# Output projection of a two-layer trunk: the first two column groups interleaved, and the last quarter of its input transposed without TensorE

## The chip, the cores and the metric

The kernel runs on one core of a Trainium2 chip. The metric is the device time of one execution in microseconds (us), as the median of several. Beside it stands one profiled execution, from which all rows below come.

## The reference, cut to what matters

Two layers run one after the other on 256 positions of width 2048. Each layer computes a large input projection, four token mixers, four gated branch projections, and then the part that is changed here:

```python
    for b, yb_ in enumerate((ya, yb, yc, yd)):
        term = gates[:, :, b] * jnp.einsum('bsw,wd->bsd', yb_, w_branch[b])
        merged = term if merged is None else merged + term
    out = rmsnorm(jnp.einsum('bsd,de->bse', merged, w_out), post_g)
    return x + out
```

`merged` is 256 x 2048 and `w_out` is 2048 x 2048. To multiply them, TensorE needs `merged` transposed, with its 2048 columns on the partitions.

## The kernel before, in words

**Products in three terms.** Every float32 factor is split into a high part that TensorE takes and the low rest. A product is hi x hi + hi x lo + lo x hi, so each tile costs three matmuls (lines L1571, L1572, L1573).

**Weight chunks.** All weights stream through a ring of four slots (`SLOTS = 4`), a chunk of 256 rows by 512 columns (512 KB) at a time. One chunk passes four hands. SyncE (SP) issues its load into `raw` (L386). ScalarE (ACT) rounds it into `w_hi` (L599). VectorE (DVE) subtracts and writes `w_lo` (L956). TensorE (PE) runs 12 matmuls on it: 2 row blocks of 128, 2 tiles of 128 positions, 3 terms. The slots give the rules of the ring: the load of chunk j waits until `w_lo` of chunk j-4 is written, and ACT's split of chunk j waits until PE has done chunk j-4. Each engine follows an order that is written out by hand, and waits on semaphores.

**The output projection.** It is cut into four groups of 512 columns of `w_out`, each of eight chunks (`NG = 4`, `CPG = 8`), which begin at chunk number `OUT0`. In what follows o0 to o31 are these 32 chunks in the order in which PE takes them. Before the change, o0 to o7 are group 0, o8 to o15 group 1, and so on. Chunk c of a group multiplies rows 256c to 256c+255 of the transposed `merged`, so chunks 0 and 1 need its first quarter, 2 and 3 its second, 4 and 5 its third, 6 and 7 its last. A quarter is ready when ACT has written its high part and DVE its low part into `lhs`; the steps are called M0 to M3.

**Two ways to transpose a quarter.** The first three quarters (M0, M1, M2) go without PE. DVE transposes 32 x 32 blocks (`blocks_turned`, L1012, steps mt0 to mt2), SP moves the blocks to their places with 16 DMAs (`move`, L330), and ACT (`merged_hi`, L630) and DVE (`merged_lo`, L1020) split the result. The 16 DMAs stand in SP's own queue, two ahead of each of eight weight loads. The last quarter cannot begin before the last merge (of branch gate 15, L1387 and L1391) is done. It is transposed on PE: eight transposes of 128 x 128 (`turn_heads`, L1587) stand between o2 and o3, then ACT (`turned_hi`, L613) and DVE (`turned_lo`, L993) split it out of PSUM. Right after it, ACT computes a square root (L894), which loads another activation table.

**The drains.** When a group is complete, ACT takes squares of its two banks (L901, L903) and DVE multiplies it by the norm's weights (L1503, L1505). Groups 0 and 1 use PSUM banks 0 and 1, and 2 and 3. Group 2 takes banks 0 and 1 again, so it waits for group 0's drain.

Of the kernel before, what the change touches and what calls it, by code (L numbers as in the profile page):

```python
# [7 lines left out]
F32 = mybir.dt.float32  # L8
# [3 lines left out]
ALU = mybir.AluOpType  # L12
# [28 lines left out]
for _name, _w in (("a_u", 512), ("a_v", 512), ("a_z", 512), ("b_cq", 512), ("b_ckv", 256), ("b_kr", 64),  # L41
# [7 lines left out]
KC = 2  # L49
# [24 lines left out]
DR_OUT = DR_GATE + GATES  # L74
DRAINS = DR_OUT + NG
PAIRS = 2
SEAM = [(g, c) for g in range(2) for c in range(2)] + [(g, c) for g in range(2) for c in range(2, CPG)]

GELU_C, GELU_S = 0.044715, float(np.sqrt(2.0 / np.pi))


PE_STEPS = (["A2", "B3k", "B3q", "B4", "B6",
             "C2", "C3", "C4", "C5", "D2", "C7", "D3", "D6a", "D6b", "M3", "out3"])
# [4 lines left out]
DVE_STEPS = (["rn", "garg", "A1", "gelu", "vn", "zA", "Bn", "Bt", "A2", "yAt", "B1", "yA", "zB", "ikn", "B4max",  # L88
              "pbt", "iqt", "zC", "zD", "B6", "yBt", "cqt", "C3", "sel0", "C4", "sel1", "yB", "C5max", "dt", "pct", "D2max", "C7", "yCt",
              "zr0", "pt0", "yC", "D3max", "zr1", "pt1", "D6a", "D6b", "yD", "mt0", "mt1", "mt2", "M0", "M1", "M2", "M3"] +  # L90
             [f"og{n}" for n in range(3)] + ["mp"])
POOL_STEPS = ["kr", "q", "c", "d"]
HEADS = [f"hT{b}" for b in range(8)]
# [23 lines left out]
def trunk(nc, x, x_t, w_in, a_ln_g, a_w_t, b_q_norm_g, b_kv_norm_g, b_w_uq, b_w_ukv,  # L117
          c_ik_norm_g, d_sinks, w_branch, w_out, post_norm_g, tables, masks, out):
    with ExitStack() as ctx:
# [3 lines left out]
        def sem(name):  # L123
            return ctx.enter_context(nc.semaphore(name))
# [57 lines left out]
        m0_moved = sem("m0_moved")  # L182
        m1_moved = sem("m1_moved")
        m2_moved = sem("m2_moved")
        p0_moved = sem("p0_moved")
        p1_moved = sem("p1_moved")
        n_moved = sem("n_moved")
# [111 lines left out]
        def in_rows(ap):  # L299

            return ap.rearrange("p (i c) -> p i c", c=NW)
# [8 lines left out]
        m0_blocks, m0_turned = in_rows(proj[:, 1, 0:1024]), in_rows(proj[:, 0, 2048:3072])  # L310
        m1_blocks, m1_turned = in_rows(proj[:, 1, 1024:2048]), in_rows(proj[:, 0, 3072:4096])
        m2_blocks, m2_turned = in_rows(proj[:, 1, 2048:3072]), in_rows(proj[:, 0, 4096:5120])
        p0_blocks, p0_turned = in_rows(proj[:, 1, 0:1024]), in_rows(probT[:, 0:1024])
        p1_blocks, p1_turned = in_rows(proj[:, 1, 0:2048]), in_rows(probT)
        n_blocks, n_turned = in_rows(wide[:, 1, 0:1536]), in_rows(wide[:, 0, 0:1536])
# [5 lines left out]
        def _(sp):  # L321

            def move(dst, src, i, moved):

                a = i // 2
                p = slice(32 * a, 32 * (a + 1))
                blocks = src[p].rearrange("p i (kt b s) -> p i kt b s", b=4, s=32)
                for b in (2 * (i % 2), 2 * (i % 2) + 1):
                    to = dst[32 * b:32 * (b + 1)].rearrange("p i (kt a s) -> p i kt a s", a=4, s=32)
                    sp.dma_start(to[:, :, :, a], blocks[:, :, :, b]).then_inc(moved, 16)  # L330

            def moves(l, j):
# [31 lines left out]
                if GATE0 + 15 * CG + 7 <= j < GATE0 + 15 * CG + 7 + 8:  # L364
                    sp.wait_ge(dve_s.sem, dve_s.at(l, "mt2"))
                    move(m2_turned, m2_blocks, j - (GATE0 + 15 * CG + 7), m2_moved)
                if GATE0 + 7 * CG + 13 <= j < GATE0 + 7 * CG + 13 + 8:
                    sp.wait_ge(dve_s.sem, dve_s.at(l, "pt0"))
                    move(p0_turned, p0_blocks, j - (GATE0 + 7 * CG + 13), p0_moved)
# [32 lines left out]
            for l in range(DEPTH):  # L402
# [46 lines left out]
                                load_residual(sp, out if l > 0 else x, n)  # L449
                            load(l, j, src)  # L450

                for g in range(NG):
                    for c in range(CPG):
                        load(l, OUT0 + c + g * CPG, of(w_out, l, KC * c, KC, g * NW, NW))

            for t in range(TT):
                for n in range(NG):
# [133 lines left out]
        def _(act):  # L591
# [18 lines left out]
            def turned_hi(l, name, b, dst, scale=1.0, last=True):  # L610

                act.wait_ge(pe_s.sem, pe_s.at(l, name))
                ins = act.activation(dst, bank(b), ACT.Copy, scale=scale)  # L613
                if last:
                    ins.then_inc(*act_s.did(name))

            def moved_hi(l, name, moved, src, buf, scale):

# [41 lines left out]
            for l in range(DEPTH):  # L660
# [227 lines left out]
                last.then_inc(act_drained, 1)  # L888
                splits(l, j, j + 4)
                merged_hi(l, 2, m2_moved, m2_turned, GATE0 + (GATES - 1) * CG + 5)  # L890
                splits(l, j + 4, j + 5)
                for i in range(2):
                    turned_hi(l, "M3", 6 + i, lhs[:, 0, 12 + 2 * i:14 + 2 * i].rearrange("p k s -> p (k s)"), last=(i == 1))
                act.activation(root[:, 0:1], ss[:, 0, 0:1], ACT.Sqrt)  # L894
                splits(l, j + 5, j + 8)

                def out_squares(n):

                    act.wait_ge(mm_done, l * CHUNKS + OUT0 + (n + 1) * CPG + SLOTS)
# [36 lines left out]
        def _(dve):  # L936
# [54 lines left out]
            def turned_lo(l, name, b, dst, hi, scale=1.0, last=True):  # L991

                ins = dve.scalar_tensor_tensor(out=dst, in0=bank(b), scalar=scale, in1=hi.bitcast(F32),  # L993
                                               op0=ALU.mult, op1=ALU.subtract)
                if last:
                    ins.then_inc(*dve_s.did(name))

            def both(buf, i, k):
                return (buf[:, i, k:k + 2].rearrange("p k s -> p (k s)"))
# [92 lines left out]
            for l in range(DEPTH):  # L1092
# [395 lines left out]
                splits(l, j, j + 2)  # L1488
                merge(GATES - 1, lambda: splits(l, j + 2, j + 3))
                splits(l, j + 3, j + 4)  # L1490
                merged_lo(l, 2, m2_turned)
                splits(l, j + 4, j + 5)
                dve.wait_ge(act_s.sem, act_s.at(l, "M3"))
                for i in range(2):
                    turned_lo(l, "M3", 6 + i, both(lhs, 1, 12 + 2 * i), both(lhs, 0, 12 + 2 * i), last=(i == 1))
                splits(l, j + 5, j + 8)

                def out_drain(n):

                    dve.wait_ge(mm_done, l * CHUNKS + OUT0 + (n + 1) * CPG + SLOTS)  # L1500
# [6 lines left out]
                for n in range(1, NG):  # L1507
                    j = OUT0 + n * CPG
                    splits(l, j, j + 4)
                    out_drain(n - 1)  # L1510
                    splits(l, j + 4, j + 8)

                def tile_rms(t):

# [45 lines left out]
        def _(pe):  # L1560
# [98 lines left out]
            for l in range(DEPTH):  # L1659
# [233 lines left out]
                    chunks(l, j + CPG, yT[:, b % 2], NW, 2, 0, CPB, CPB)  # L1893

                seen(dve_s, "M1")
                for n in range(NG):
                    if n == 0:
                        pe.wait_ge(act_drained, l * DR_OUT + DR_OUT + PAIRS)
                    elif n == 1:
                        pe.wait_ge(dve_drained, l * DRAINS + DR_OUT + PAIRS)  # L1900
                    else:
                        seen(act_s, f"sq{n - 2}1")
                        pe.wait_ge(dve_drained, l * DRAINS + DR_OUT + n - 1 + PAIRS)
                    j = OUT0 + n * CPG
                    b0 = (0, 2, 0, 6)[n]
                    if n == 0:
# [8 lines left out]
                    elif n < NG - 1:  # L1915
# [74 lines left out]
```

## Time and profile before

| | |
|---|---|
| median of 3 runs | 1664.13 us (1664.1 to 1664.16) |
| the profiled execution's own time | 1665.31 us |
| its span, first to last instruction | 1663.5 us |
| PE busy | 1652.7 us (99%) |
| weight loads of PE (PEld) busy | 1375.4 us (83%) |
| DVE busy | 1052.8 us (63%) |
| ACT busy | 775.8 us (47%) |
| HBM read | 318.07 MB |

The profiled execution took 1.8 us more than its span, and 1.2 us more than the median of the unprofiled runs. Engines other than PE have free time on the whole; what they wait for is mostly PE, or each other along the four hands of a chunk.

### The profile page before, as it was taken

The page shows a single profiled execution, that of the slowest core. Times are in us where ns is not written, and L with a number is a line of the kernel's source. Part 1 is how long each engine was busy: PE and PEld are TensorE (multiplying, and loading weights), DVE is VectorE, ACT ScalarE, POOL GpSimd, SP SyncE. Part 2 cuts the span into 40 slices and gives each one's busy share as a digit, 9 for nine tenths or more (in the row PEclk, how much of TensorE's full clock was granted, in tenths as well). Part 3 has the DMA queues.
Part 4 walks back from the last instruction along what each step waited for, and adds up shares of the span by engine and source line. Part 5 has one row for each costly group of instructions (what it writes and reads, how often), then busy time and mean ns, then how long its engine had stood idle before and what let it go on. Part 6 is the DMA issues. An engine that isn't in the chain of part 4 may idle for free.

```text
span 1663.5 us, 20160 instructions
## 1 busy us (share of the span) xinstructions
PE 1652.7 (99%) x7676; PEld 1375.4 (83%) x7676; DVE 1052.8 (63%) x1324; ACT 775.8 (47%) x991; POOL 184.2 (11%) x223
## 2 busy tenths in 40 slices
PE   9999999999999999999999999999999999999997
PEld 7888888888888888888888888888888888888886
DVE  6458657777566555565574595676775665555654
ACT  7444444444444444445454544444454454444543
POOL 1000118520000000000010001294200000000000
PEclk9999999999999999999999999999999999999999
DMA  9765875876967867776586659668669677668663
GB/s 340 218 192 169 210 219 157 209 204 182 231 172 199 233 211 231 216 210 201 176 260 192 195 163 229 202 166 217 175 197 239 172 215 211 213 215 237 191 211 131
DMA packets 313889, 341.45 MB, mean 205 GB/s; under 512 B 156672, under 2 KB 207104, under 8 KB 313536
## 3 DMA queue, kind: packets, MB, share of 16 engines
q1 hardware_dynamic: 311776, 333.38, 69.9%
q0 software_dynamic: 1728, 6.50, 1.4%
q8 instruction: 60, 0.98, 0.2%
q14 instruction: 37, 0.30, 0.1%
q10 hardware_dynamic: 288, 0.28, 0.1%
HBM read 318.07 MB, written 4.19 MB: 194 GB/s over the span
## 4 chain that ended last, share of the span: by engine, by line
PE 99%; DMA 1%; DVE 0%; ACT 0%; DVEq 0%; SPq 0%; issue 0%
PE ps L1571 31%; PE ps L1572 31%; PE ps L1573 31%; PE ps L1615 1%; DMA raw<-in_w_in_dram 1%; PE ps L1638 1%; PE ps L1587 1%; PE ps L1932 0%; PE ps L1930 0%; PE ps L1931 0%; PE ps L1832 0%; PE ps L1651 0%; PE ps L1768 0%; PE ps L1767 0%; PE ps L1766 0%; PE ps L1670 0%
## 5 line engine op out<-in xcount | busy, mean ns | idle before, releaser
L956 DVE TENSOR_TENSOR w_lo<-raw,w_hi 128x1024 fp32r<-128x1024 f32 (+1 forms) x573 | 712.6, 1254 | 542.5 <-ACT w_hi L599 540.6
L599 ACT ACTIVATE w_hi<-raw 128x1024 fp32r<-128x1024 f32 (+1 forms) x583 | 612.7, 1056 | 781.8 <-PE ps L1573 658.4
L1571 PE MATMUL ps<-w_hi,lhs 128*128 128x512 f32 (+1 forms) x1988 | 774.2, 389 | 0.7 <-DVE w_lo L956 0.7
L1572 PE MATMUL ps<-w_lo,lhs 128*128 128x512 f32 (+1 forms) x1988 | 770.9, 388 | 0.0
L1573 PE MATMUL ps<-w_hi,lhs 128*128 128x512 f32 (+1 forms) x1988 | 770.8, 388 | 0.0
L1571 PEld LDWEIGHTS ps<-w_hi,lhs 128*128 128x128 f32 x1988 | 373.1, 188 | 78.6 <-issue 3.6
L1573 PEld LDWEIGHTS ps<-w_hi,lhs 128*128 128x128 f32 x1988 | 373.1, 188 | 75.4
L1572 PEld LDWEIGHTS ps<-w_lo,lhs 128*128 128x128 f32 x1988 | 373.2, 188 | 74.0
L1571 PE MATMUL ps<-w_hi,yT 128*128 128x512 f32 (+1 forms) x280 | 107.2, 383 | 0.0
L1572 PE MATMUL ps<-w_lo,yT 128*128 128x512 f32 (+1 forms) x280 | 107.2, 383 | 0.0
L1573 PE MATMUL ps<-w_hi,yT 128*128 128x512 f32 (+1 forms) x280 | 107.2, 383 | 0.0
L483 POOL TENSOR_TENSOR tmp<-proj,tabs 128x512 f32<-128x512 f32 (+2 forms) x28 | 28.5, 1018 | 336.8 <-DVE proj L1255 266.8
L1573 PEld LDWEIGHTS ps<-w_hi,yT 128*128 128x128 f32 x280 | 52.6, 188 | 10.3
L1571 PEld LDWEIGHTS ps<-w_hi,yT 128*128 128x128 f32 x280 | 52.6, 188 | 10.2
L1572 PEld LDWEIGHTS ps<-w_lo,yT 128*128 128x128 f32 x280 | 52.6, 188 | 10.2
L587 POOL DMA_DIRECT2D proj<-in_post_norm_g_dram x2 | 1.2, 577 | 422.6 <-DVE yT L1460 422.6
L813 ACT ACTIVATE gate<-ps,rn_half 128x512 f32<-128x512 f32 x60 | 37.5, 677 | 0.0
L583 POOL TENSOR_TENSOR w_lo<-raw,w_hi 128x1024 fp32r<-128x1024 f32 x10 | 24.0, 2399 | 120.2 <-ACT w_hi L599 101.6
L1387 DVE SCALAR_TENSOR_TENSOR gate<-gate,ps 128x512 f32<-128x512 f32 x48 | 30.7, 681 | 1.8 <-PE ps L1573 1.8
L638 ACT ACTIVATE area<-ps,nmx 128x128 f32<-128x128 f32 (+2 forms) x64 | 25.1, 416 | 11.8 <-DVE nmx L1329 11.8
L507 POOL DMA_DIRECT2D out_dram<-wide x4 | 2.9, 725 | 249.0 <-DVE wide L1085 249.0
L1391 DVE TENSOR_TENSOR wide<-wide,gate 128x1024 f32<-128x1024 f32 x24 | 29.4, 1226 | 0.8
(198 smaller groups left out, 862.1 us busy)
## 6 DMA issues: line engine op xcount, KB each, us to landing
raw<-in_w_in_dram SPq DMA_DIRECT2D x256, 512.0 KB, 4.8
raw<-in_w_in_dram SPq DMA_DIRECT2D x191, 502.0 KB, 4.5
raw<-in_w_branch_dram SPq DMA_DIRECT2D x64, 512.0 KB, 4.4
raw<-in_w_out_dram SPq DMA_DIRECT2D x64, 512.0 KB, 4.6
raw<-in_b_w_uq_dram SPq DMA_DIRECT2D x6, 512.0 KB, 5.7
proj<-proj SPq DMA_DIRECT2D x96, 32.0 KB, 3.5
wide<-in_x_dram SPq DMA_DIRECT2D x4, 512.0 KB, 7.2
raw<-in_b_w_ukv_dram SPq DMA_DIRECT2D x4, 512.0 KB, 4.8
```

Of the source, the lines that this page charges most:

```text
L483: pool.tensor_tensor(a, src, c4, ALU.mult)
L583: pool.tensor_tensor(wslot(w_lo, s, n), wslot(raw, s, n), wslot(w_hi, s, n).bitcast(F32), ALU.subtract).then_inc(pool_lo, 1)
L599: act.activation(wslot(w_hi, s, n), wslot(raw, s, n), ACT.Copy).then_inc(hi_done, 1)
L638: last = act.activation(prob[:, at + h * width + first:at + (h + 1) * width], bank(b, a + first, width - first), ACT.Exp, bias=nmx[:, t, h ...
L813: last = act.activation(gate[:, t], bank(t), ACT.Tanh, scale=rn_half[:, t:t + 1])
L956: dve.tensor_tensor(wslot(w_lo, s, n), wslot(raw, s, n), wslot(w_hi, s, n).bitcast(F32), ALU.subtract).then_inc(lo_done, 1)
L1387: last = dve.scalar_tensor_tensor(out=dst, in0=gate[:, t], scalar=1.0, in1=bank(2 + t), op0=ALU.add, op1=ALU.mult)
L1391: last = dve.tensor_tensor(cols, cols, gate[:], ALU.add)
L1571: pe.matmul(o, hi, wh[:, k], start=a, stop=False)
L1572: pe.matmul(o, hi, wl[:, k], start=False, stop=False)
L1573: mm = pe.matmul(o, lo, wh[:, k], start=False, stop=z)
L1587: return pe.transpose(ps[0:n, b, col:col + P], src, ident)
```

## The change

Three things change in both layers.

- The chunks of groups 0 and 1 share their time. PE takes chunks 0 to 5 of group 0, chunks 0 to 5 of group 1, then chunks 6 and 7 of group 0, then 6 and 7 of group 1. So o6 is now the first chunk of group 1, and the last quarter of `merged` is wanted at o12 instead of o6. A table `OUT` holds the order for SP and PE.
- The last quarter goes the way of the other three: DVE transposes blocks (new step mt3), SP moves them with 16 DMAs, ACT and DVE split them from SBUF. PE's eight transposes and the two helpers that split out of PSUM are gone.
- These 16 DMAs stand in SP's queue as four ahead of each of four weight loads, o6 to o9. The drains of groups 0 and 1 stand two chunks apart, at the ends of o13 and o15.

```diff
+OUT = ([(n, c) for n in range(2) for c in range(6)] + [(n, c) for n in range(2) for c in range(6, CPG)] +
+       [(n, c) for n in range(2, NG) for c in range(CPG)])
+OUT_END = [max(i for i, (m, _) in enumerate(OUT) if m == n) for n in range(NG)]
...
+        m3_blocks, m3_turned = m0_blocks, m0_turned
...
+                if OUT0 + 6 <= j < OUT0 + 6 + 4:
+                    sp.wait_ge(dve_s.sem, dve_s.at(l, "mt3"))
+                    for i in range(2):
+                        move(m3_turned, m3_blocks, 2 * (j - (OUT0 + 6)) + i, m3_moved)
...
-                for g in range(NG):
-                    for c in range(CPG):
-                        load(l, OUT0 + c + g * CPG, of(w_out, l, KC * c, KC, g * NW, NW))
+                for i, (n, c) in enumerate(OUT):
+                    load(l, OUT0 + i, of(w_out, l, KC * c, KC, n * NW, NW))
...
-                splits(l, j + 4, j + 5)
-                for i in range(2):
-                    turned_hi(l, "M3", 6 + i, lhs[:, 0, 12 + 2 * i:14 + 2 * i].rearrange("p k s -> p (k s)"), last=(i == 1))
+                splits(l, j + 4, j + 10)
+                merged_hi(l, 3, m3_moved, m3_turned, GATE0 + (GATES - 1) * CG + 7)
                 act.activation(root[:, 0:1], ss[:, 0, 0:1], ACT.Sqrt)
-                splits(l, j + 5, j + 8)
...
-                for n in range(1, NG):
-                    j = OUT0 + n * CPG
-                    splits(l, j, j + 4)
-                    out_squares(n - 1)
-                    splits(l, j + 4, j + 8)
+                splits(l, j + 10, j + 18)
+                out_squares(0)
+                splits(l, j + 18, j + 20)
+                out_squares(1)
+                splits(l, j + 20, j + 28)
+                out_squares(2)
+                splits(l, j + 28, j + 32)
...
+                dve.wait_ge(dve_drained, l * DRAINS + DR_OUT + PAIRS)
+                blocks_turned(m3_blocks, wide[:, :, 3 * NW:4 * NW]).then_inc(*dve_s.did("mt3"))
                 merged_lo(l, 2, m2_turned)
-                splits(l, j + 4, j + 5)
-                dve.wait_ge(act_s.sem, act_s.at(l, "M3"))
-                for i in range(2):
-                    turned_lo(l, "M3", 6 + i, both(lhs, 1, 12 + 2 * i), both(lhs, 0, 12 + 2 * i), last=(i == 1))
-                splits(l, j + 5, j + 8)
+                splits(l, j + 4, j + 10)
+                merged_lo(l, 3, m3_turned)
...
+                for i, (n, c) in enumerate(OUT):
+                    if n > 1:
+                        break
+                    if (n, c) == (0, 4):
+                        seen(dve_s, "M2")
+                    if (n, c) == (1, 0):
+                        pe.wait_ge(dve_drained, l * DRAINS + DR_OUT + PAIRS)
+                    if (n, c) == (0, 6):
+                        seen(dve_s, "M3")
+                    chunk(l, OUT0 + i, OUT0 + i, lhs, KC * c, KC, NW, 2 * n, c == 0, c == CPG - 1)
...
-                        chunks(l, j, lhs, NW, b0, 0, 3)
-                        pe.wait_ge(dve_drained, l * DRAINS + DR_OUT + PAIRS)
-                        turn_heads(6, wide[:, :, 3 * NW:4 * NW], 4).then_inc(*pe_s.did("M3"))
-                        chunks(l, j, lhs, NW, b0, 3, 4)
-                        seen(dve_s, "M2")
-                        chunks(l, j, lhs, NW, b0, 4, 6)
-                        seen(dve_s, "M3")
-                        chunks(l, j, lhs, NW, b0, 6, CPG)
```

The program lists of the two kernels show where rows moved. First SP's queue in layer 0, from the load of o3 on (`raw<-in_w_out_dram`), before the change:

```order
L330 DMA proj<-proj 32x8x32 [waits dve_steps,lo_done]
L330 DMA proj<-proj 32x8x32
L386 DMA raw<-in_w_out_dram 128x2x512
L386 DMA raw<-in_w_out_dram 128x2x512 [waits lo_done] x27
L386 DMA raw<-in_w_in_dram 128x2x502 [waits lo_done] x66
```

The same place of the changed kernel, where L335 is the line of the moves and L395 that of the loads:

```order
L335 DMA proj<-proj 32x8x32 [waits dve_steps,lo_done]
L335 DMA proj<-proj 32x8x32
L395 DMA raw<-in_w_out_dram 128x2x512
L395 DMA raw<-in_w_out_dram 128x2x512 [waits lo_done]
L335 DMA proj<-proj 32x8x32 [waits dve_steps,lo_done]
L335 DMA proj<-proj 32x8x32 x3
L395 DMA raw<-in_w_out_dram 128x2x512
L335 DMA proj<-proj 32x8x32 [waits dve_steps,lo_done]
L335 DMA proj<-proj 32x8x32 x3
L395 DMA raw<-in_w_out_dram 128x2x512
```

The pair of moves at the top is the last of the third quarter, ahead of o4's load. Behind o5's load, which has none, each of the loads of o6 to o9 (two of the four are shown) now stands behind four moves, the first of which waits for DVE's step mt3.

Then ACT's queue in layer 0 before the change, from M2 on (`w_hi<-raw` are splits of chunks, the first of them o4's):

```order
L630 ACTIVATE lhs<-proj 128x512 [waits mm_done,m2_moved]
L630 ACTIVATE lhs<-proj 128x512
L599 ACTIVATE w_hi<-raw 128x1024 [waits mm_done,raw_loaded1]
L613 ACTIVATE lhs<-ps 128x512 [waits pe_steps] x2
L894 ACT_TABLE_LOAD
L894 ACTIVATE root<-ss 128x1
L599 ACTIVATE w_hi<-raw 128x1024 [waits mm_done,raw_loaded2]
L599 ACTIVATE w_hi<-raw 128x1024 [waits mm_done,raw_loaded3]
```

And with the change:

```order
L599 ACTIVATE w_hi<-raw 128x1024 [waits mm_done,raw_loaded1]
L599 ACTIVATE w_hi<-raw 128x1024 [waits mm_done,raw_loaded2]
L599 ACTIVATE w_hi<-raw 128x1024 [waits mm_done,raw_loaded3]
L599 ACTIVATE w_hi<-raw 128x1024 [waits mm_done,raw_loaded0]
L599 ACTIVATE w_hi<-raw 128x1024 [waits mm_done,raw_loaded1]
L599 ACTIVATE w_hi<-raw 128x1024 [waits mm_done,raw_loaded2]
L631 ACTIVATE lhs<-proj 128x512 [waits mm_done,m3_moved]
L631 ACTIVATE lhs<-proj 128x512
L894 ACT_TABLE_LOAD
L894 ACTIVATE root<-ss 128x1
L599 ACTIVATE w_hi<-raw 128x1024 [waits mm_done,raw_loaded3]
```

The last quarter's high part, the table load and the square root stood between the splits of o4 and o5; they now stand between those of o9 and o10.

## Rows read from the trace of the kernel before

**Rows 1.** The page's chain of work that ended last, shares by engine.

```profile
PE 99%; DMA 1%; DVE 0%; ACT 0%; DVEq 0%; SPq 0%; issue 0%
```

**Rows 2.** All waits of PE: who waited for whom, us in total, times, longest.

```profile
PE ps L1658 <- DVE sel L1089: 1.2, 1, 1.2
PE ps L1571 <- DVE w_lo L956: 0.7, 1, 0.7
```

**Rows 3.** Timeline of PE around the transposes: start, duration, engine, line, tile, count.

```profile
741.00 0.39 PE L1571 MATMUL ps<-w_hi,lhs 128*128 128x512 f32 x1
...
749.16 1.03 PE L1587 MATMUL ps<-tabs,wide 128*128 128x128 f32 x8
...
750.27 0.40 PE L1572 MATMUL ps<-w_lo,lhs 128*128 128x512 f32 x1
...
1574.72 1.03 PE L1587 MATMUL ps<-tabs,wide 128*128 128x128 f32 x8
```

**Rows 4.** Timeline of DVE: block transposes of M2's quarter, then layer 0's output part.

```profile
718.87 1.30 DVE L1012 STREAM_TRANSPOSE proj<-wide 128x512 f32<-128x512 f32 x2
...
744.87 1.22 DVE L956 TENSOR_TENSOR w_lo<-raw,w_hi 128x1024 fp32r<-128x1024 f32 x1
746.00 1.29 DVE L1020 TENSOR_TENSOR lhs<-proj,lhs 128x512 fp32r<-128x512 f32 x2
```

**Rows 5.** Timeline of SP's queue: a load, two moves, the next load.

```profile
733.07 0.64 SPq L386 DMA_DIRECT2D raw<-in_w_out_dram  x1
733.82 1.24 SPq L330 DMA_DIRECT2D proj<-proj  x2
735.10 0.60 SPq L386 DMA_DIRECT2D raw<-in_w_out_dram  x1
```

**Rows 6.** Single lines in stretches with moves: issue in ns, least, median, longest.

```profile
L330 SPq DMA_DIRECT2D proj<-proj x16: 591/610/1517, 666.9 to 684.4; - x16
...
L386 SPq DMA_DIRECT2D raw<-in_w_out_dram x5: 602/605/1397, 727.6 to 740.5; - x5
...
L330 SPq DMA_DIRECT2D proj<-proj x16: 591/598/612, 1545.8 to 1565.4; - x16
```

**Rows 7.** Weight loads in three stretches, each with its time from issue to landing.

```profile
L386 SPq DMA_DIRECT2D raw<-in_w_out_dram x1: 368/368/368, 755.1 to 755.1; - x1
...
DMA to landing us min/median/max: 3.6/3.6/3.6
...
L386 SPq DMA_DIRECT2D raw<-in_w_out_dram x1: 602/602/602, 740.5 to 740.5; - x1
...
DMA to landing us min/median/max: 4.3/4.3/4.3
...
L386 SPq DMA_DIRECT2D raw<-in_w_in_dram x5: 626/695/722, 563.4 to 573.7; - x5
...
DMA to landing us min/median/max: 4.5/5.1/5.5
```

**Rows 8.** Timeline of ACT: M2's high part, table load, square root, splits.

```profile
742.22 1.14 ACT L630 ACTIVATE lhs<-proj 128x512 fp32r<-128x512 f32 x2
...
751.34 1.28 ACT L894 ACT_TABLE_LOAD   x1
752.63 0.20 ACT L894 ACTIVATE root<-ss 128x1 f32<-128x1 f32 x1
752.74 4.07 ACT L599 ACTIVATE w_hi<-raw 128x1024 fp32r<-128x1024 f32 x4
```

**Rows 9.** Timeline of ACT at the drain of group 0.

```profile
763.91 1.06 ACT L599 ACTIVATE w_hi<-raw 128x1024 fp32r<-128x1024 f32 x1 [0.92 <-PE ps L1573]
...
767.36 0.19 ACT L903 ACTIVATION_READ_ACCUMULATOR gate<-ps 128x1 f32 x1
```

**Rows 10.** PE's only wait between chunks, and the windows row (PEclk is granted clock).

```profile
15.25 0.46 PE L1571 MATMUL ps<-w_hi,lhs 128*128 128x502 f32 x1 [0.74 <-DVE w_lo L956]
...
14.00:16.00 2.00, 1.26 (x6) 0.77 (x5) 1.98 (x4) 1.82 (x4) 0.00 (x0) 1.00 1.05 378
```

More of the change, by code:

```diff
@@ L82 @@
 PE_STEPS = (["A2", "B3k", "B3q", "B4", "B6",
-             "C2", "C3", "C4", "C5", "D2", "C7", "D3", "D6a", "D6b", "M3", "out3"])
+             "C2", "C3", "C4", "C5", "D2", "C7", "D3", "D6a", "D6b", "out3"])
 ACT_STEPS = (["ss", "gsq", "gelu", "zA", "B1", "zB", "yA", "B3k", "B3q", "B4", "zC", "zD",
@@ L89 @@
               "pbt", "iqt", "zC", "zD", "B6", "yBt", "cqt", "C3", "sel0", "C4", "sel1", "yB", "C5max", "dt", "pct", "D2max", "C7", "yCt",
-              "zr0", "pt0", "yC", "D3max", "zr1", "pt1", "D6a", "D6b", "yD", "mt0", "mt1", "mt2", "M0", "M1", "M2", "M3"] +
+              "zr0", "pt0", "yC", "D3max", "zr1", "pt1", "D6a", "D6b", "yD", "mt0", "mt1", "mt2", "M0", "M1", "mt3", "M2", "M3"] +
              [f"og{n}" for n in range(3)] + ["mp"])
@@ L184, in trunk @@
         m2_moved = sem("m2_moved")
+        m3_moved = sem("m3_moved")
         p0_moved = sem("p0_moved")
@@ L608, in drain @@
                 act.activation(dst, bank((q % 2) * 2, 0, dst.shape[-1]), ACT.Copy, scale=scale).then_inc(act_drained, 1)
[L610 to L615, printed above, removed]
             def moved_hi(l, name, moved, src, buf, scale):
@@ L890, in _ @@
                 merged_hi(l, 2, m2_moved, m2_turned, GATE0 + (GATES - 1) * CG + 5)
-                splits(l, j + 4, j + 5)
-                for i in range(2):
-                    turned_hi(l, "M3", 6 + i, lhs[:, 0, 12 + 2 * i:14 + 2 * i].rearrange("p k s -> p (k s)"), last=(i == 1))
+                splits(l, j + 4, j + 10)
+                merged_hi(l, 3, m3_moved, m3_turned, GATE0 + (GATES - 1) * CG + 7)
                 act.activation(root[:, 0:1], ss[:, 0, 0:1], ACT.Sqrt)
-                splits(l, j + 5, j + 8)
                 def out_squares(n):
-                    act.wait_ge(mm_done, l * CHUNKS + OUT0 + (n + 1) * CPG + SLOTS)
+                    if n > 0:
+                        act.wait_ge(act_s.sem, act_s.at(l, f"sq{n - 1}1"))
+                    act.wait_ge(mm_done, l * CHUNKS + OUT0 + OUT_END[n] + 1 + SLOTS)
                     b0 = (n % 2) * 2
@@ L989, in mean_square @@
                                                 ALU.mult, ALU.add, dst)
[L991 to L996, printed above, removed]
             def both(buf, i, k):
@@ L1490, in _ @@
                 splits(l, j + 3, j + 4)
+                dve.wait_ge(dve_drained, l * DRAINS + DR_OUT + PAIRS)
+                blocks_turned(m3_blocks, wide[:, :, 3 * NW:4 * NW]).then_inc(*dve_s.did("mt3"))
                 merged_lo(l, 2, m2_turned)
-                splits(l, j + 4, j + 5)
-                dve.wait_ge(act_s.sem, act_s.at(l, "M3"))
-                for i in range(2):
-                    turned_lo(l, "M3", 6 + i, both(lhs, 1, 12 + 2 * i), both(lhs, 0, 12 + 2 * i), last=(i == 1))
-                splits(l, j + 5, j + 8)
+                splits(l, j + 4, j + 10)
+                merged_lo(l, 3, m3_turned)
                 def out_drain(n):
-                    dve.wait_ge(mm_done, l * CHUNKS + OUT0 + (n + 1) * CPG + SLOTS)
+                    dve.wait_ge(mm_done, l * CHUNKS + OUT0 + OUT_END[n] + 1 + SLOTS)
                     dve.wait_ge(post_loaded, l * 16 + 16)
@@ L1505, in out_drain @@
                     dve.tensor_tensor(wide[:, 0, c], bank(b0), post_g[:, c], ALU.mult).then_inc(dve_drained, 1)
[L1507 to L1511, printed above, removed]
+                splits(l, j + 10, j + 18)
+                out_drain(0)
+                splits(l, j + 18, j + 20)
+                out_drain(1)
+                splits(l, j + 20, j + 28)
+                out_drain(2)
+                splits(l, j + 28, j + 32)
                 def tile_rms(t):
@@ L1895, in _ @@
                 seen(dve_s, "M1")
[L1896 to L1899, printed above, removed]
-                        pe.wait_ge(dve_drained, l * DRAINS + DR_OUT + PAIRS)
-                    else:
-                        seen(act_s, f"sq{n - 2}1")
-                        pe.wait_ge(dve_drained, l * DRAINS + DR_OUT + n - 1 + PAIRS)
+                pe.wait_ge(act_drained, l * DR_OUT + DR_OUT + PAIRS)
+                for i, (n, c) in enumerate(OUT):
[4 more added lines that the diff above has]
+                    if (n, c) == (1, 0):
+                        pe.wait_ge(dve_drained, l * DRAINS + DR_OUT + PAIRS)
+                    if (n, c) == (0, 6):
+                        seen(dve_s, "M3")
+                    chunk(l, OUT0 + i, OUT0 + i, lhs, KC * c, KC, NW, 2 * n, c == 0, c == CPG - 1)
+                for n in range(2, NG):
+                    seen(act_s, f"sq{n - 2}1")
+                    pe.wait_ge(dve_drained, l * DRAINS + DR_OUT + n - 1 + PAIRS)
                     j = OUT0 + n * CPG
                     b0 = (0, 2, 0, 6)[n]
-                    if n == 0:
-                        chunks(l, j, lhs, NW, b0, 0, 3)
-                        pe.wait_ge(dve_drained, l * DRAINS + DR_OUT + PAIRS)
-                        turn_heads(6, wide[:, :, 3 * NW:4 * NW], 4).then_inc(*pe_s.did("M3"))
-                        chunks(l, j, lhs, NW, b0, 3, 4)
-                        seen(dve_s, "M2")
-                        chunks(l, j, lhs, NW, b0, 4, 6)
-                        seen(dve_s, "M3")
-                        chunks(l, j, lhs, NW, b0, 6, CPG)
-                    elif n < NG - 1:
+                    if n < NG - 1:
                         chunks(l, j, lhs, NW, b0, 0, CPG)
```

## The prediction

> **What bounds the kernel now.** I read the page's chain of work first: 99% of it is PE [rows 1]. Then the list of PE's waits: over the whole execution it waits twice, 1.2 us before its first matmul and 0.7 us once between chunks, 1.9 us in all [rows 2]. So nothing can be gained by shortening a wait; time falls only if PE has less to do, and it rises with every wait that the change makes. The timeline of PE around the transposes gives the beat: three chunks take 749.16 - 741.00 = 8.16 us, so a chunk takes 2.72 us and a matmul 0.227 us [rows 3]. The timelines of DVE, SP and ACT, and the landings of loads, then tell how early a chunk's weights are ready, which the change alters.
>
> **The gain: no transposes on PE.** Without them, o3's first matmul would start at 749.16 and its second at 749.39; the second started at 750.27 [rows 3]. That is 0.88 us, and layer 1 has the same eight transposes of the same length [rows 3]. Two layers: 1.76 us. This part is certain, since PE has nothing else to wait for there. Matmuls and weight loads of the 32 chunks stay as many as they were; only their order differs.
>
> **What moves on DVE.** Two block transposes of 128 x 512 take 1.30 us [rows 4]. They stand behind the low part of o3 and ahead of M2's, so they run from 746.00 to 747.30, where M2's low part started before [rows 4]. M2's low part (1.29 us) then ends near 748.6 and o4's low part (1.22 us) near 749.8. Without transposes PE wants both at 741.00 + 4 x 2.72 = 751.88. The delay costs nothing while these 2.1 us last; beyond them each tenth is a tenth of the end.
>
> **What moves on SP: here the cost arises.** The load of o6 and the four moves before it now wait for mt3, so SP resumes near 747.4 (a tenth for the hand-over, an estimate). From the start of a pair of moves to the load behind it is 735.10 - 733.82 = 1.28 us, so four moves hold a load back by 2.56 us. Behind a load of 0.60 us SP needs about 0.1 us more [rows 5]. The loads of o6 to o9 thus follow each other in 0.70 + 2.56 = 3.26 us, while PE eats a chunk in 2.72. They start at 749.96, 753.22, 756.48 and 759.74. Nothing but SP's own queue holds them in this stretch, so each delay there reaches o9 in full.
>
> **Landing.** Nothing before shows four moves per load. The lower bound is a load without moves after a pause, 3.6 us. The upper bound is the stretch with two moves of 64 KB per load, the same bytes as four of 32 KB, where loads come every 2.72 us: 5.1 us. A load behind two moves after a pause took 4.3 us [rows 7]. I take 4.4: the bytes of the upper bound, but 0.54 us more room per load, which is nearer to the pause.
>
> The Trainium skill (DMA: Bandwidth & Descriptors, section on the anatomy of one DMA) gives a transfer a fixed 2.0 us and the rest at 436 GB/s, fitted on the GpSimd path. For 512 KB that makes 3.2 us, an estimate. By it the whole change would come out 0.6 us faster, long issues left out. The trace disagrees: even the lone load took 3.6 us.
>
> **From landing to PE.** ACT's split takes 1.06 us [rows 9] and DVE's 1.22 us [rows 4], about 2.3 us together. With 4.4 us, the loads land at 754.4, 757.6, 760.9 and 764.1, and the chunks are ready at 756.7, 759.9, 763.2 and 766.4. PE wants o6 at 757.3, o7 at 760.0, o8 at 762.8, o9 at 765.5. So o6 and o7 come just in time, o8 is 0.4 late, and PE has lost 0.9 us by o9.
>
> **What moves on ACT: the worst chunk is o10.** Its load has no moves and is early enough. But between the splits of o9 and o10 ACT now has M3's high part (1.14 us, as M2's), the table load (1.28) and the square root (0.20) [rows 8]. From o9's landing to o10's low part: 1.06 + 1.14 + 1.28 + 0.20 + 1.05 + 1.22 = 5.95, less about 0.1 because ACT starts one instruction before the last ends (752.74 against 752.63 + 0.20 [rows 8]): 5.85 us. So o10 is ready at 764.14 + 5.85 = 769.99; PE wants it at 741.00 + 10 x 2.72 = 768.20. It is 1.79 us late, which contains the earlier 0.9. Before the change the same table load stood right after the transposes, at 751.34, with PE two chunks of weights ahead. From o11 on the splits are back to back and gain on PE, which needs 2.72 us a chunk.
>
> **What stays hidden.** The last move is issued near 759.1; even with a load's 5.1 us it lands at 764.2, before ACT comes to M3 at 765.1. M3's low part follows by 767.6, and o12 wants it at 773.64 or later. Group 0's drain took from 763.91 to 767.55, 3.64 us [rows 9]. Group 2 now starts two chunks, 5.44 us, after group 0's end, so 1.8 us are left. Group 1's banks are not wanted again in this part.
>
> **Long issues.** In stretches with moves, one issue out of a burst often takes far longer than 0.60 us: 1.52 and 1.40 in two of the bursts for the first three quarters, none over 0.61 in another [rows 6]. Of these six bursts (three a layer), four have one or more of 1.15 us or longer. The extra is 0.55 to 0.92 us; I take 0.75 each, for 4 in 6 of the two new bursts: 1.0 us for both layers, and 0 to 1.84 as bounds.
>
> **The sum.** Per layer 1.79 late less 0.88 saved is 0.91; two layers 1.8; with long issues 2.8 us. The profiled execution would take 1665.31 + 2.8 = 1668.1 us. It lies 1.2 us above the median of the other runs, which I expect again, so the median would be 1664.13 + 2.8 = 1666.9 us, 0.17% more. About 0.2% (3.3 us) is what a measurement of this kernel can tell from no change, so this counts as no change, though near its edge.
>
> **Rivals.**
> - *Slower by over 0.2%.* The same burst on SP, but with PE's loss at 2.55 us or more per layer (0.88 + 3.33 / 2). Landings of 5.1 us lose 1.79 + 0.7 = 2.49 us by themselves, and 4.4 us with a long issue in each layer loses 2.54: either is the edge, any more of one or both passes it. With 5.1 us and long issues of 0.75 in both layers: 2 x (2.49 + 0.75 - 0.88) = 4.7 us, 1668.8. For it speak the four bursts in six; against it, that loads have 3.26 us here.
> - *All hidden.* If loads landed within 2.6 us of issue, nothing would be late and the change would bring its 1.76 us: 1662.4. Against it speaks the lone load's 3.6 us, with which a layer still loses 0.99 and the total is +0.2 us.
> - *The clock falls in the new waits.* At half the clock a chunk takes at most 2 x 2.72, so one slow chunk in each layer adds up to 5.4 us: 1672.3. Against it: PE's one wait between chunks, 0.74 us, stands in a stretch with granted clock 1.00 throughout [rows 10], that is at 2.4 GHz; the new waits are as short. The Trainium skill (TensorE: Matmul & The Clock Gate, part 1) has an idle array go down to half its clock; by that rule the trace agrees only so far that a wait of this length does not do it.
> - *Faster by over 0.2%.* It would need 3.3 us; the transposes are 1.76 and PE has no other idle time.
>
> **How the numbers follow.** The forecast, PE waiting on o8 to o10 with a net loss of up to 3.3 us: 0.56, its own range 1664.3 (landings of 3.6, no long issue) to 1667.4. Slower by landings or long issues: 0.33. Hidden, or nearly: 0.06. Clock: 0.03. Faster: 0.02. So faster 0.02, same 0.56 + 0.06 = 0.62, slower 0.33 + 0.03 = 0.36. The range for 8 in 10 goes from 1663.0, part of the way to the hidden case, to 1669.2, which is 5.1 us landings with the longest extra in both layers: 2 x (2.49 + 0.92 - 0.88) = 5.1 us.
>
> **What would show it.** In the profile after: no PE transposes from `wide` between o2 and o3; four moves before each of four loads, 3.2 to 3.4 us from load to load; landings of 4 to 5 us there; a new entry among PE's waits, on `w_lo`, of 1 to 3 us in each layer, the longest share of it at o10 right behind the table load. The prediction is wrong if PE has no such wait (then the splits run further ahead than I think), if it waits for M3 or at group 2 instead, or if loads overtake the beat because moves issue faster in fours than in pairs.

## The result, and the profile after

| | before | after |
|---|---|---|
| median | 1664.13 us (13 runs) | 1667.57 us (13 runs) |
| lowest to highest | 1663.75 to 1664.52 | 1665.9 to 1669.46 |
| profiled execution, its span | 1665.31, 1663.5 | 1668.43, 1666.6 |

The changed kernel takes 1.002 times as long [1.0013 to 1.0027], 3.44 us more. 1666.9 us was forecast, 2.8 more. The runs of the changed kernel lie 3.6 us apart, those of before 0.8.

All waits of PE in the changed kernel, from the list of waits (us in total, times, longest), to be held against [rows 2]:

```profile
PE ps L1568 <- DVE w_lo L959: 4.9, 7, 1.5
PE ps L1655 <- DVE sel L1085: 1.2, 1, 1.2
```

Seven waits on `w_lo` stand where one stood. One of them is the old one near the start; the other six are in the timeline of PE, with the first matmuls of both output parts and the last matmul of all (a bracket holds the wait that ended there):

```profile
740.88 0.39 PE L1568 MATMUL ps<-w_hi,lhs 128*128 128x512 f32 x1
...
763.69 0.50 PE L1568 MATMUL ps<-w_hi,lhs 128*128 128x512 f32 x1 [0.86 <-DVE w_lo L959]
...
768.28 0.50 PE L1568 MATMUL ps<-w_hi,lhs 128*128 128x512 f32 x1 [1.53 <-DVE w_lo L959]
...
771.78 0.50 PE L1568 MATMUL ps<-w_hi,lhs 128*128 128x512 f32 x1 [0.48 <-DVE w_lo L959]
...
1569.25 0.39 PE L1568 MATMUL ps<-w_hi,lhs 128*128 128x512 f32 x1
...
1591.56 0.50 PE L1568 MATMUL ps<-w_hi,lhs 128*128 128x512 f32 x1 [0.25 <-DVE w_lo L959]
...
1595.14 0.50 PE L1568 MATMUL ps<-w_hi,lhs 128*128 128x512 f32 x1 [0.57 <-DVE w_lo L959]
...
1598.65 0.50 PE L1568 MATMUL ps<-w_hi,lhs 128*128 128x512 f32 x1 [0.49 <-DVE w_lo L959]
...
1658.41 0.39 PE L1926 MATMUL ps<-w_hi,lhs 128*128 128x512 f32 x1
```

These are o8, o9 and o10 of each layer. Measure the loss by the beat, not by the brackets: o10 is due 10 x 2.72 = 27.2 us after o0. In layer 0 it starts 771.78 - 740.88 = 30.90 after it, 3.70 late; in layer 1 1598.65 - 1569.25 = 29.40, 2.20 late. That is 5.9 us for both layers, where the six brackets add up to 4.18: each restart also carries the modelled tail of the last matmul and one slower first matmul, about 0.29 us by this difference. After o10's own slow restart, o11 is 3.85 and 2.35 late. Less the 1.76 us of the transposes, the two output parts lose 4.1 us up to o10 and 4.4 up to o11, and nothing more behind it. PE's last matmul starts at 1658.41; in before it started at 1654.26 (its row stands with e7 below), 4.15 earlier; the other 0.3 lies outside the output parts, where this execution of before was slower by that.

From the last matmul to the end of the span it is 1666.6 - 1658.41 = 8.2 us here, and 1663.5 - 1654.26 = 9.2 us in before, though nothing was changed there. The difference is the last transfer of the output. The DMA view from its issue to the end, first of before, then of the changed kernel (KB, and us from issue to landing), with the one instruction fetch that falls into it in before:

```profile
q14 instruction: 1, 0.01, 1.4%
...
out_dram<-wide SPq DMA_DIRECT2D x1, 256.0 KB, 3.6
...
out_dram<-wide SPq DMA_DIRECT2D x1, 256.0 KB, 2.6
```

In e4 and e5 below, which have the transposes on PE as before has, it takes 3.2 and 3.1 us, and such a fetch falls into it too. In the changed kernel and the six other runs without them it takes 2.6, and the fetch comes before its issue. So about 0.5 us of that 1.0 goes with the kernel, and the rest with this execution of before. Whether the fetch is the cause was not tried.

SP's queue in layer 0 (`x4` is four moves, the second number the time that their issue takes) answers to [rows 5]; behind it layer 1's, of which the first and the last load are shown:

```profile
747.25 2.56 SPq L335 DMA_DIRECT2D proj<-proj  x4
749.86 0.60 SPq L395 DMA_DIRECT2D raw<-in_w_out_dram  x1
...
756.45 0.60 SPq L395 DMA_DIRECT2D raw<-in_w_out_dram  x1
757.15 3.27 SPq L335 DMA_DIRECT2D proj<-proj  x4
760.46 3.56 SPq L395 DMA_DIRECT2D raw<-in_w_out_dram  x4
...
1578.23 0.60 SPq L395 DMA_DIRECT2D raw<-in_w_out_dram  x1
...
1588.13 3.78 SPq L395 DMA_DIRECT2D raw<-in_w_out_dram  x4
```

A load follows a load every 3.3 us, as forecast, except in layer 0 ahead of o9: there four moves take 3.27 us in place of 2.56. The single lines of `raw` for the loads of o6 to o9, layer 0 and then layer 1, answer to [rows 7]:

```profile
L395 SPq DMA_DIRECT2D raw<-in_w_out_dram x4: 602/602/604, 749.9 to 760.5; - x4
...
DMA to landing us min/median/max: 4.1/4.5/5.4
...
L395 SPq DMA_DIRECT2D raw<-in_w_out_dram x4: 602/602/604, 1578.2 to 1588.1; - x4
...
DMA to landing us min/median/max: 4.2/4.3/4.6
```

Last the timeline of ACT from o9's split on, beside [rows 8]:

```profile
765.90 1.06 ACT L607 ACTIVATE w_hi<-raw 128x1024 fp32r<-128x1024 f32 x1 [3.53 <-DMA raw<-in_w_out_dram]
766.87 1.13 ACT L631 ACTIVATE lhs<-proj 128x512 fp32r<-128x512 f32 x2
768.02 1.28 ACT L894 ACT_TABLE_LOAD   x1
769.31 0.20 ACT L894 ACTIVATE root<-ss 128x1 f32<-128x1 f32 x1
769.42 3.90 ACT L607 ACTIVATE w_hi<-raw 128x1024 fp32r<-128x1024 f32 x4
```

ACT waits 3.53 us for o9's weights. Then M3, the table load and the root stand ahead of o10's split, whose weights (issued at 761.11) landed 2.2 us before it: the splits behind it run back to back. The load is late first, ACT second, and PE meets both at o10.

### The profile page after: what moved, and what is told of

The parts are those of the page before. It is cut to its first block, busy times and chain, and to the rows that moved or that the text cites. A ratio compares the mean times of both kernels' runs of the same rounds, so it can differ in the third digit from the quotient of the medians.

```text
span 1666.6 us, 20178 instructions
## 1 busy us (share of the span) xinstructions
PE 1652.8 (99%) x7660; PEld 1373.0 (82%) x7660; DVE 1055.5 (63%) x1328; ACT 775.8 (47%) x991; POOL 183.0 (11%) x223
## 4 chain that ended last, share of the span: by engine, by line
PE 95%; DVE 1%; DMA 1%; SPq 1%; ACT 1%; issue 0%; DVEq 0%; ACTq 0%
PE ps L1568 30%; PE ps L1569 30%; PE ps L1570 30%; PE ps L1612 1%; SPq L335 1%; DVE w_lo L959 1%; PE ps L1635 1%; DMA raw<-in_w_out_dram 1%; DMA raw<-in_w_in_dram 1%; PE ps L1584 0%; PE ps L1926 0%; PE ps L1924 0%; PE ps L1925 0%; PE ps L1829 0%; PE ps L1648 0%
## 5 line engine op out<-in xcount | busy, mean ns | idle before, releaser
L492 POOL TENSOR_TENSOR tmp<-proj,tabs 128x256 f32<-128x256 f32 (+2 forms) x28 | 30.1, 1075 | 0.0
```

The lines of the kernel that those rows point to most:

```text
L492: pool.tensor_tensor(b[:, :, 0], src[:, :, 1], s3, ALU.mult)
```

## The experiments

Each ran beside the kernel before on the same chip (1664.26 us beside e1 to e4, 1663.94 beside e5 to e8), with 11 runs each and three of e6; all edits are to the changed kernel, except where said. In e1 and e8 the moves of the last quarter are left out, so that their last quarter comes from an earlier one's data.

**e1_no_moves.** Are the moves and SP's wait the whole loss?

```diff
-                if OUT0 + 6 <= j < OUT0 + 6 + 4:
-                    sp.wait_ge(dve_s.sem, dve_s.at(l, "mt3"))
-                    for i in range(2):
-                        move(m3_turned, m3_blocks, 2 * (j - (OUT0 + 6)) + i, m3_moved)
...
-                act.wait_ge(moved, l * 256 + 256)
+                if n < 3:
+                    act.wait_ge(moved, l * 256 + 256)
```

> The changed kernel without the 16 moves of the last quarter in each layer (SP neither waits for mt3 nor issues them; the last quarter is then computed from the data of an earlier quarter, so that part of the result is left out). Theory 1, that SP's queue holds the weight loads back: the loads of o6 to o9 go out as early as before the change, PE has no wait on w_lo in the output part, and the whole 1.76 us of the transposes is won: 1662.4 us, 0.3 to 0.4% under the changed kernel's 1667.6. Theory 2, that the new order of the chunks or the table load between the splits of o9 and o10 costs by itself: PE still waits at o10 and the time stays above 1664. Theory 3, that the transposes cost nothing on PE: 1664.1.

1661.75 us (1661.33 to 1662.13), 0.9985 of before [0.9977 to 0.9994]. The list of PE's waits of e1 is down to two, both near the start of the program:

```profile
PE ps L1652 <- DVE sel L1082: 1.2, 1, 1.2
PE ps L1717 <- ACT w_hi L689: 0.9, 1, 0.9
```

DVE's transposes, ACT's M3 and the table load are all still in their places, and cost nothing by themselves. The whole loss hangs on the moves or on SP's wait for them.

**e8_wait_no_moves.** Which of the two? e1 with the wait put back ahead of o6's load:

```diff
+                if j == OUT0 + 6:
+                    sp.wait_ge(dve_s.sem, dve_s.at(l, "mt3"))
```

> The changed kernel without the 16 moves, but with SP's wait for mt3 ahead of the load of o6 (the last quarter is again computed from an earlier one's data). It parts the two things that hold SP: the wait for DVE's transposes (3.5 us later than o6's load went before) and the issue of the moves (2.56 us for each of four loads). Theory 1, that the issues cost: the loads of o6 and o7 go at 747.3 and 747.9, those of o8 and o9 when their slots are free, PE never waits, 1661.8 us as without both. Rival, that the late start is what PE feels: waits on w_lo at o6 to o8 and a time above 1663.

1661.59 us (1661.16 to 1662.0), 0.9985 [0.9976 to 0.9994], and no wait of PE in the output parts. So SP may wait until mt3, as long as it has only loads to issue then. What costs is the moves in its queue. Do they cost by their issue or by their traffic? The landings of the loads of o6 to o9 in layer 0 of e8, where no moves run beside them:

```profile
DMA to landing us min/median/max: 4.1/5.2/5.6
```

They land no faster than behind moves (4.1 to 5.4), o9's itself in 5.6 us against 5.4, though here the four are issued within 3.4 us and not 10.6, so they may hold up each other. But o9's load is issued 9.8 us after o0 in e8 (750.05 - 740.26) and 19.6 after it in the changed kernel (760.46 - 740.88). What came later is the issue.

**e3_moves_later.** Is it the place of the moves or their traffic? All 16 are issued still, two loads later, and ACT and DVE take M3 behind o11's split:

```diff
-                if OUT0 + 6 <= j < OUT0 + 6 + 4:
+                if OUT0 + 8 <= j < OUT0 + 8 + 4:
                     sp.wait_ge(dve_s.sem, dve_s.at(l, "mt3"))
...
-                        move(m3_turned, m3_blocks, 2 * (j - (OUT0 + 6)) + i, m3_moved)
+                        move(m3_turned, m3_blocks, 2 * (j - (OUT0 + 8)) + i, m3_moved)
...
-                splits(l, j + 4, j + 10)
+                splits(l, j + 4, j + 12)
```

> The changed kernel with the same 16 moves, still four to a load, but ahead of the loads of o8 to o11 instead of o6 to o9, and M3 split behind o11's split instead of o9's. Theory 1 (SP's queue): o6 and o7 load as early as before the change, o8's load starts near 752.3 instead of 756.5 in layer 0's time, each load is then some 4 us earlier against the beat, PE does not wait, and M3 is ready near 770 against 773.6: 1662.4 us, faster than both kernels. Rival, that the moves' traffic on the DMA engines delays the loads wherever they stand: the waits remain and the time stays near 1667.

1662.14 us (1661.7 to 1662.9), 0.9988 [0.9979 to 0.9997]. SP's queue in layer 0 of e3:

```profile
740.44 5.94 SPq L395 DMA_DIRECT2D raw<-in_w_out_dram  x4
749.54 2.56 SPq L335 DMA_DIRECT2D proj<-proj  x4
752.14 0.60 SPq L395 DMA_DIRECT2D raw<-in_w_out_dram  x1
...
756.14 3.39 SPq L335 DMA_DIRECT2D proj<-proj  x4
```

The row of four loads holds those of o6 and o7, which now go out when their slots come free. Their weights are thus in store when the slow stretch begins, and o8's load is out at 752.14, where the changed kernel has it at 756.45. PE waits once in the output parts, 0.19 us at o12, which by the beat costs 0.47 us. The same moves, the same bytes and even one long issue (3.39) cost no more than that there. This takes out the rival that their traffic slows the loads so far that PE must wait, wherever they stand.

**e2_sqrt_early.** How much of the loss at o10 is the table load? The root, whose sum has been ready long before, goes between the splits of o5 and o6:

```diff
-                splits(l, j + 4, j + 10)
+                splits(l, j + 4, j + 6)
+                act.activation(root[:, 0:1], ss[:, 0, 0:1], ACT.Sqrt)
+                splits(l, j + 6, j + 10)
                 merged_hi(l, 3, m3_moved, m3_turned, GATE0 + (GATES - 1) * CG + 7)
-                act.activation(root[:, 0:1], ss[:, 0, 0:1], ACT.Sqrt)
```

> The changed kernel with the square root and its table load moved from behind M3 to between the splits of o5 and o6, where ACT waits over 6 us in the trace. By the chain of the prediction, o10 is then ready 1.5 us earlier and o9's lateness decides instead: the waits at o10 (0.48 and 0.49 us in the trace) go, those at o8 and o9 stay, so 0.7 us less in each layer, 1.4 in both: 1666.2 us. If the table load were the main cause, the time would fall to 1664 or below; if it cost nothing, 1667.6.

1666.38 us (1665.92 to 1667.08), 1.0014 [1.0005 to 1.0023]. The timeline of PE in e2 shows all its waits in the output parts:

```profile
763.12 0.50 PE L1569 MATMUL ps<-w_hi,lhs 128*128 128x512 f32 x1 [0.78 <-DVE w_lo L960]
...
767.52 0.50 PE L1569 MATMUL ps<-w_hi,lhs 128*128 128x512 f32 x1 [1.38 <-DVE w_lo L960]
...
1589.94 0.50 PE L1569 MATMUL ps<-w_hi,lhs 128*128 128x512 f32 x1 [0.29 <-DVE w_lo L960]
...
1593.43 0.50 PE L1569 MATMUL ps<-w_hi,lhs 128*128 128x512 f32 x1 [0.43 <-DVE w_lo L960]
```

Those at o8 and o9 stay, those at o10 are gone. The excess over before falls from 3.44 to 2.12 us, so the table load is worth about 1.3 us in the two layers by the medians, though each of the two loads lasts 1.28. By the beat, PE loses 0.93 and 0.94 us from o9 to o11 in the changed kernel, and 0.15 and 0.14 in e2. So the table load with its square root, 1.48 us long, costs 0.8 us per layer; the rest fits behind PE's own 2.72 us on o9. The intervals of the two ratios overlap; the missing waits are the firmer evidence.

**e4_order_only.** Does the new order of chunks cost or bring anything? The transposes are back on PE between o2 and o3, with PSUM splits as before, in the new order:

```diff
+                    if (n, c) == (0, 3):
+                        pe.wait_ge(dve_drained, l * DRAINS + DR_OUT + PAIRS)
+                        turn_heads(6, wide[:, :, 3 * NW:4 * NW], 4).then_inc(*pe_s.did("M3"))
...
-                if OUT0 + 6 <= j < OUT0 + 6 + 4:
-                    sp.wait_ge(dve_s.sem, dve_s.at(l, "mt3"))
...
```

> The kernel before with the new order of the chunks alone: six chunks of groups 0 and 1 each, then two each, the drains two chunks apart, but the last quarter still transposed on PE. If the order costs nothing by itself (theory 1): the time of the kernel before, 1664.1 within 0.4, and no wait of PE in the output part. Rival, that group 2 waits for the drain of group 0 (two chunks behind its end instead of eight): up to some us more, and a wait of PE at o16.

1664.38 us (1663.89 to 1664.95), 1.0001 [0.9993 to 1.001], and no wait of PE in the output parts. By itself the order is worth nothing, within 0.1% in either direction.

**e5_twice_turned.** What is a set of eight transposes worth? The kernel before, with the eight made a second time:

```diff
                         pe.wait_ge(dve_drained, l * DRAINS + DR_OUT + PAIRS)
+                        turn_heads(6, wide[:, :, 3 * NW:4 * NW], 4)
                         turn_heads(6, wide[:, :, 3 * NW:4 * NW], 4).then_inc(*pe_s.did("M3"))
```

> The kernel before with the eight transposes of the last quarter made twice in each layer (the same values into the same banks). It prices the part of the change that was called certain. Theory 1, that they cost PE what the timeline shows: eight more take 8 x 0.11 = 0.9 us in each layer (0.79 from the first transpose to the next matmul in the trace, 0.88 with that matmul's slower start, of which the second eight pay only the first part), 1.6 to 1.8 in both: 1665.9 us. Rival, that they hide behind PE's weight loads or queue: 1664.2.

1665.65 us (1665.36 to 1665.86), 1.001 [1.0002 to 1.0019]: 1.71 us more for two layers. PE's timeline in e5:

```profile
748.40 1.91 PE L1587 MATMUL ps<-tabs,wide 128*128 128x128 f32 x16
750.06 0.48 PE L1571 MATMUL ps<-w_hi,lhs 128*128 128x512 f32 x1
```

Sixteen take 1.66 us from start to start, 0.104 each.

**e6_old_order.** What if the order isn't changed, so that M3 is wanted at o6?

```diff
-OUT = ([(n, c) for n in range(2) for c in range(6)] + [(n, c) for n in range(2) for c in range(6, CPG)] +
-       [(n, c) for n in range(2, NG) for c in range(CPG)])
+OUT = [(n, c) for n in range(NG) for c in range(CPG)]
```

> The changed kernel with the old order of the chunks (group 0 whole, then group 1) and the DMA way of the last quarter. M3 is wanted at o6 and not at o12. From the trace of the changed kernel M3's low part ends at 769.4 in layer 0 and 1596.3 in layer 1, which is 28.5 and 27.0 us after the output part began, and o6 is due 16.3 after it. Theory 1: PE waits some 12 and 11 us at o6, other waits vanish behind it, and the time is 1664.1 + 23 - 1.8 = 1685 us. Rival, that M3 comes earlier when PE waits (nothing ahead of it on ACT needs PE): it doesn't, because the loads of o6 to o9 on SP set it; under 1675 would speak for the rival.

1687.1 us (1686.5 to 1687.35), 1.0138 [1.0123 to 1.0154]. PE waits at o6 in each layer, and comes back slowly, as its timeline shows:

```profile
756.40 0.39 PE L1569 MATMUL ps<-w_hi,lhs 128*128 128x512 f32 x1
767.60 0.80 PE L1567 MATMUL ps<-w_hi,lhs 128*128 128x512 f32 x1 [10.81 <-DVE lhs L1015]
768.19 0.63 PE L1568 MATMUL ps<-w_lo,lhs 128*128 128x512 f32 x1
768.62 0.63 PE L1569 MATMUL ps<-w_hi,lhs 128*128 128x512 f32 x1
...
771.91 0.39 PE L1568 MATMUL ps<-w_lo,lhs 128*128 128x512 f32 x1
...
1605.10 0.80 PE L1567 MATMUL ps<-w_hi,lhs 128*128 128x512 f32 x1 [10.56 <-DVE lhs L1015]
...
1608.15 0.40 PE L1568 MATMUL ps<-w_lo,lhs 128*128 128x512 f32 x1
```

With the way over DVE and SP as it stands, the order thus saves 20 us (e6 against the changed kernel), and costs nothing (e4).

**e7_moves_later_sqrt_early.** Both repairs, e3 with the root between the splits of o5 and o6 as in e2.

> The version with the moves ahead of o8 to o11, and besides the square root with its table load between the splits of o5 and o6. In the version before this one PE waited 0.19 us at o12 in layer 0, behind the table load and a long issue. Theory 1: that wait goes and nothing else changes, 1662.0 us, not to be told from 1662.1; the table load has cost only where ACT had no time left. If it cost by itself, both layers would be 1.5 us shorter: 1659.

1661.67 us (1661.32 to 1662.16), 0.9986 [0.9977 to 0.9995]: 2.3 us below before, and 5.9 below the changed kernel by the medians. PE has no wait in the output parts. Its timeline in layer 1, o0's first and the last matmul:

```profile
1564.67 0.39 PE L1569 MATMUL ps<-w_hi,lhs 128*128 128x512 f32 x1
...
1651.49 0.39 PE L1927 MATMUL ps<-w_hi,lhs 128*128 128x512 f32 x1
```

They are 86.82 us apart. The same two in the timeline of before:

```profile
1566.56 0.39 PE L1571 MATMUL ps<-w_hi,lhs 128*128 128x512 f32 x1
...
1654.26 0.39 PE L1932 MATMUL ps<-w_hi,lhs 128*128 128x512 f32 x1
```

There they are 87.70 apart. It is 0.88 less, the price of the eight transposes to the hundredth; in layer 0, whose rows are not shown, it is 87.39 against 88.30, 0.91 less. That e7 is faster than before is shown by its interval. Against e3 (0.9988) it can't be told apart.

## Why the prediction was right, and where its terms were off

**The gain (1.76) held.** e7's output parts are 0.91 and 0.88 us shorter, and e5 pays 1.71 for the reverse.

**SP's burst held, place and pace.** SP resumes at 747.25 (forecast 747.4), the loads follow each other in 3.30 us (3.26), and PE's new waits stand at o8, o9 and o10 alone. e8 and e3 show that the cause is the issue time of the moves ahead of the next loads: not the wait for mt3, and not the moves' traffic, since the loads land no faster without it.

**What was to stay hidden did.** PE waits neither for M3 nor for group 0's drain at o16, and e1 runs DVE's and ACT's new work without a wait of PE. The clock stays up; the windows rows of the changed kernel over both stretches of waits have it in the column before the last two (1.00, 2.4 GHz):

```profile
762.00:773.00 11.00, 8.13 (x33) 5.75 (x32) 6.15 (x7) 7.44 (x10) 0.00 (x0) 1.00 0.73 239
1590.00:1600.00 10.00, 8.69 (x36) 6.23 (x35) 6.29 (x7) 7.45 (x10) 0.00 (x0) 1.00 0.77 254
```

**The chain behind o9's landing held within 0.05 us.** 5.85 us were forecast. o9's load is issued at 760.46 and lands 5.42 us later, at 765.88; 5.85 more is 771.73, and PE takes o10 at 771.78. In layer 1 it is 1588.13 + 4.62 + 5.85 = 1598.60 against 1598.65.

**One of its signs failed.** The longest share of the wait was to stand at o10, behind the table load. It stands at o9 (1.53 and 0.57 us by the brackets, against 0.48 and 0.49 at o10). By the start of o9, PE had lost 2.92 and 1.41 us, where 0.9 was forecast. What was added behind it up to o10, 0.78 and 0.79, is close to the 0.89 of the forecast. So the late landings made more of the loss than the prediction had it, and the table load's part was about right.

**The landing (4.4) was too short where it counts.** It is right for the median of the four loads (4.5 and 4.3), but o10 hangs on o9's alone, the last of them, and that one took the longest: 4.6 us in layer 1, which with SP's pace makes 2.20 late in place of 1.79, and 5.4 in layer 0. The last load differs from the other three in what follows it: not four moves, but two more loads within 1.2 us (o10's and o11's, at 761.11 and 761.62). In e2, e3 and e6 the last of the four is the slowest too, in e7 it is not, so that this is the reason is not shown. For the last load the upper bound (5.1) was nearer in one of the two layers.

**The long issues (1.0 for both layers) came near in size, and perhaps by another rule.** One came, in layer 0, 0.71 us long (3.27 - 2.56), in the burst ahead of o9; it moved o9's issue from 759.74 to 760.46. With the long landing behind it, o10 was 3.70 late in place of the 1.79 forecast: 0.72 of issue, 1.02 of landing, 0.12 because o0 began earlier, at 740.88 instead of 741.00, and 0.05 in the chain behind it. I had taken it for chance, four bursts in six. The traces say more. A fetch of instructions (16 KB on a queue of its own) falls into the same microsecond. The DMA view of the changed kernel from 757 to 758 us, packets, MB and share:

```profile
q8 instruction: 1, 0.02, 8.1%
```

The long issue begins at 757.78. In e2, e3 and e7 the fetch falls at 757, 756 and 755 us, each within a burst of moves, and each has one group of four that took 3.38 to 3.48 us there. In e6, where PE stands still from 756.8 to 767.6, the fetch falls at 769 behind the last move, and all four groups take 2.55 or 2.56. In layer 1 none of these five has a fetch that begins during the moves, and none has a long group. In before, the three bursts of layer 0 each hold a fetch (668, 698 and 727 us) and a long issue right beside it, of which [rows 6] shows the first and the last. Over the ten kernels, 34 bursts of moves hold such a fetch, and 33 of them an issue of over 0.8 us. Before's first burst of layer 1 has long ones too (1.34 and 1.17 for one move) without a fetch, so there is another cause as well. That the fetch makes the issue long was seen only in this coincidence; no run was made to move the fetch alone.

**The sum.** Forecast: 2 x 1.79 + 1.0 - 1.76 = 2.8. In the profile: 3.70 + 2.20 - 1.76 = 4.1, and over the medians 3.44; the profiled execution lies 0.9 above its own median, and such a distance fits the 3.6 us between the runs. That a profiled execution lies 1.2 us above the median again was no rule: in the other eight runs it lies between 0.5 below and 0.8 above. The error is one of size, in the landing at o9 (0.2 and 1.0 us longer) and in where the loss arises; the mechanism, SP's burst, held. Part of the nearness is luck: the 0.5 us that the last transfer gives back was in no term; without it the loss would have been near 3.9. The wide range (to 1669.2) holds the outcome; the forecast's own (to 1667.4) misses it by 0.2 us, and 3.44 lies just past the 3.3 that were to part no change from "slower by landings or long issues". With an interval of 1.0013 to 1.0027 the two can't be told apart by the time. By the trace, layer 0 went as that rival had it, with a landing over 5.1 and a long issue, and layer 1 nearly as forecast. "All hidden" and the clock are out. By the Trainium skill (DMA: Bandwidth & Descriptors, anatomy of one DMA) 512 KB would take 3.2 us, an estimate from its fit to the GpSimd path. These traces do not agree: behind four moves the loads took 4.1 us or more in the changed kernel, and 3.9 or more in all runs.

**What else was gained, and what is open.** e1, e3, e7 and e8 lie 2.1 to 2.5 us below before, though the transposes are worth 1.76. The difference is inside each interval, but the traces show a place for it: the last transfer of the output, which lands 0.5 us sooner in all the kernels without the transposes than in e4 and e5 (2.6 against 3.2 and 3.1). 1.76 and 0.5 make 2.3, and e7 measured 2.27. Why it lands sooner is open. Why the changed kernel's runs lie further apart than those of the others is only argued: with no chunk in store, whatever a load lands later is lost to PE.

## What to carry to other kernels

When work is taken off the engine that bounds the kernel and given to a queue, price the queue in its own unit: here 16 small DMAs cost SP 0.64 us each, with which SP fell 0.6 us per chunk behind PE, and that was more than the 0.88 us that PE saved. Before a slow stretch in such a queue, let the loads that are already allowed go first; letting two loads go ahead turned a loss of 3.4 us into a gain of 2.1. And look at what stands between the last late load and the next chunk on the other engines: a table load that cost nothing while PE had chunks in store (e1) cost 0.8 us per layer where it had none (e2).

## What was not expected of the hardware

PE's clock. Waits of 0.25 to 1.53 us left the granted clock at 1.00. In e6, PE idled for 11 us, and the windows rows (the last three columns are granted clock, DMA share, GB/s) show what it did in the meantime:

```profile
757.00:762.00 5.00, 0.00 (x0) 0.00 (x0) 2.29 (x2) 1.75 (x2) 0.00 (x0) 0.95 0.82 184
762.00:767.00 5.00, 0.00 (x0) 0.00 (x0) 2.06 (x4) 2.96 (x4) 0.00 (x0) 0.50 0.95 355
770.00:772.00 2.00, 2.00 (x7) 1.57 (x6) 0.00 (x0) 0.00 (x0) 0.00 (x0) 0.56 0.00 0
```

The clock fell to 0.50, that is to 1.2 GHz, while PE stood still, and PE came back at it. From 767.60 to 771.91 us (the rows of e6 above) ten matmuls take 4.31 us, most of them 0.43 apart, in place of 10 x 0.227 = 2.27: 2.0 us. In layer 1 seven take 3.05 in place of 1.59: 1.5 us. These 3.5 us are more than the 2.1 by which e6 exceeded its expectation, since M3 came earlier than assumed: o6 starts 11.0 and 10.7 us late, where 12 and 11 were expected, 1.3 less. The Trainium skill (TensorE: Matmul & The Clock Gate, part 1) lets an idle array go to half its clock; for the long wait the trace agrees.
